# First scores behind va's copies, heads' high parts first, and three small VectorE operations behind the first gates

### What does this kernel compute?

```python
h = rmsnorm(x, g_pre_ffn1[l])
x = x + 0.5 * rmsnorm(swiglu(h, w_gu1[l], w_down1[l]), g_post_ffn1[l])
h = rmsnorm(x, g_pre_mix[l])
qa, ka, va, qd, kd, vd, ga, gb = jnp.split(h @ w_in[l], cuts, axis=-1)
...
lam = (jnp.exp(jnp.dot(lambda_q1[l], lambda_k1[l])) - jnp.exp(jnp.dot(lambda_q2[l], lambda_k2[l])) + lambda_init)
oa = diff_attention(qa, ka, va, lam)      # 8 heads, two softmax maps each: p0 - lam * p1
oa = (rmsnorm(oa, g_subln[l]) * (1.0 - lambda_init)).reshape(B, S, DA_V_W)
...                                       # od: windowed attention with qd, kd, vd
merged = jax.nn.sigmoid(ga) * (oa @ w_proj_a[l]) + jax.nn.sigmoid(gb) * (od @ w_proj_b[l])
...                                       # second block: rglru uses softplus(-rg_lambda)
```

### Which lines change?

It has three parts. The semaphore for the value copies is split in two, and TensorE's first scores wait for va's four copies, its first gate tile for vd's four. ScalarE's list has the eight high parts of the heads ahead of the high parts of the first three `proj_a` chunks and of the sigmoids, and no longer behind them. In VectorE's list the two one-column products of the lambda vectors and one operation on 16 columns move from ahead of the first MLP's gates to behind the second of them. No operation is added or taken away.

```diff
--- before.py
+++ after.py
@@ -342,7 +342,7 @@
         silu_ready, act_ready = sem("silu_ready"), sem("act_ready")
         act_gated, act_hi = sem("act_gated"), sem("act_hi")
         qk_ready = sem("qk_ready")
-        v_copied, gate_copied = sem("v_copied"), sem("gate_copied")
+        va_copied, vd_copied, gate_copied = sem("va_copied"), sem("vd_copied"), sem("gate_copied")
         da_scores, da_nbias, da_exp, da_mixed = sem("da_scores"), sem("da_nbias"), sem("da_exp"), sem("da_mixed")
         da_turned, da_tcopied, da_out, ot_ready = sem("da_turned"), sem("da_tcopied"), sem("da_out"), sem("ot_ready")
         dl_scores, dl_nbias, dl_exp, dl_prob = sem("dl_scores"), sem("dl_nbias"), sem("dl_exp"), sem("dl_prob")
@@ -731,7 +731,7 @@
             act_e.wait_ge(chunk_done, START["vd"])
             act_e.wait_ge(r_kept, 2)
             for b in range(4):
-                A(va[:, b // 2, (b % 2) * 512:(b % 2 + 1) * 512], ps[:, b, :], ACT.Copy, scale=rstd_t[:, b // 2:b // 2 + 1]).then_inc(v_copied, 1)
+                A(va[:, b // 2, (b % 2) * 512:(b % 2 + 1) * 512], ps[:, b, :], ACT.Copy, scale=rstd_t[:, b // 2:b // 2 + 1]).then_inc(va_copied, 1)
 
             hi_to(START["gates"] + 2)
 
@@ -787,12 +787,12 @@
 
             act_e.wait_ge(sub_var, 1)
             A(sub_root_t, sub_root_t, ACT.Sqrt).then_inc(sub_std, 1)
+            for hd in range(DA_H):
+                act_e.wait_ge(oa_ready, hd + 1)
+                A(oa_parts[:, 0, hd, :], oa[:, hd, :], ACT.Copy).then_inc(oa_hi, 1)
             hi_to(START["proj_a"] + 2)
             act_e.wait_ge(gate_copied, 13)
             A(sg[:, 0:13, :], sg[:, 0:13, :], ACT.Sigmoid).then_inc(sg_ready, 1)
-            for hd in range(DA_H):
-                act_e.wait_ge(oa_ready, hd + 1)
-                A(oa_parts[:, 0, hd, :], oa[:, hd, :], ACT.Copy).then_inc(oa_hi, 1)
             act_e.wait_ge(gate_copied, 2 * KT)
             A(sg[:, 13:16, :], sg[:, 13:16, :], ACT.Sigmoid).then_inc(sg_ready, 1)
             for n in range(KT):
@@ -1123,11 +1123,8 @@
                     link(V.tensor_scalar(angq, angq, math.pi / 2, None, ALU.add))
                     V.tensor_scalar(ang, ang, col("rope_sign"), None, ALU.mult).then_inc(rope_arg, 2)
 
-            for n in (1, 2):
-                V.tensor_tensor(small[:, n - 1:n], col(f"lambda_q{n}"), col(f"lambda_k{n}"), ALU.mult).then_inc(lam_prod, 1)
-
             lam = cols[:, COL["rg_lambda_2"]:COL["rg_lambda_2"] + 16]
-            V.scalar_tensor_tensor(small[:, 32:48], lam, -1.0, lam, ALU.mult, ALU.max).then_inc(lam_e, 1)
+
             def filter_angle(layer, piece):
 
                 if piece == 0:
@@ -1161,6 +1158,9 @@
                 one(f * FT + 2, base + 4, 1)
                 plain = 2
                 if f == 0:
+                    for n in (1, 2):
+                        V.tensor_tensor(small[:, n - 1:n], col(f"lambda_q{n}"), col(f"lambda_k{n}"), ALU.mult).then_inc(lam_prod, 1)
+                    V.scalar_tensor_tensor(small[:, 32:48], lam, -1.0, lam, ALU.mult, ALU.max).then_inc(lam_e, 1)
                     for m in range(2, 12):
                         lo(base + 3 * m + 1)
                         if m < 5:
@@ -1237,7 +1237,7 @@
             dve.wait_ge(chunk_done, START["gates"])
             for b in range(4):
                 c0, cn = (b % 2) * 512, (512, 256)[b % 2]
-                V.tensor_scalar(vd[:, b // 2, c0:c0 + cn], ps[:, 4 + b, 0:cn], rstd_t[:, b // 2:b // 2 + 1], None, ALU.mult).then_inc(v_copied, 1)
+                V.tensor_scalar(vd[:, b // 2, c0:c0 + cn], ps[:, 4 + b, 0:cn], rstd_t[:, b // 2:b // 2 + 1], None, ALU.mult).then_inc(vd_copied, 1)
 
             def gate_scale(n):
 
@@ -1961,7 +1961,7 @@
                             for m, (a, b) in enumerate(((0, hi_part(c)), (0, ring_lo[:, c % NS, :]), (1, hi_part(c)))):
                                 ins = M(ps[:, b0 + 2 * t + n, 0:w], h_parts[a][:, k, tokens], b[:, n * 512:n * 512 + w], start=(k == 0 and m == 0), stop=(k == KT - 1 and m == 2))
                     ins.then_inc(chunk_done, 1)
-            pe.wait_ge(v_copied, 8)
+            pe.wait_ge(va_copied, 4)
 
             def da_score(hd):
                 if hd >= 2:
@@ -1993,6 +1993,8 @@
             for hd in range(DA_H):
                 if hd + 1 < DA_H:
                     da_score(hd + 1)
+                if hd == 0:
+                    pe.wait_ge(vd_copied, 4)
                 gate_tile(hd)
                 if hd:
                     da_values(hd - 1)
```

### What did one profiled run look like?

One profiled execution on the slowest core, in us unless ns is written; L12 is line 12 of the kernel. 1 busy time (PEld: TensorE's weight loads), 2 busy tenths in 40 slices (PEclk: granted clock), 3 DMA queues, 4 the chain that ended last, 5 costly groups with the idle time before them and its releaser, 6 DMA issues.

```text
span 1832.2 us, 37956 instructions
## 1 busy us (share of the span) xinstructions
PE 1781.4 (97%) x14134; PEld 1714.4 (94%) x14134; DVE 1192.1 (65%) x2236; ACT 844.5 (46%) x1294; POOL 826.5 (45%) x337
## 2 busy tenths in 40 slices
PE   8999999999999999999998999999999999999997
PEld 8999987788899998977998999999999999999997
DVE  6775675575355657747574999999995555544444
ACT  5444532455564445685444555544433333334443
POOL 4666585742766665700006789300014444444442
PEclk9999999999999999999998999999999999999998
DMA  7655453622445553533554555433345555555553
GB/s 248 220 181 186 143 178 113 194 93 84 161 148 184 184 186 112 185 126 103 167 181 149 172 185 178 158 130 130 128 139 184 183 183 183 183 184 184 183 185 102
DMA packets 83908, 297.69 MB, mean 162 GB/s; under 512 B 10244, under 2 KB 12709, under 8 KB 83558
## 3 DMA queue, kind: packets, MB, share of 16 engines
q1 hardware_dynamic: 81664, 290.82, 48.3%
q10 hardware_dynamic: 2150, 5.57, 0.9%
HBM read 295.30 MB, written 1.05 MB: 162 GB/s over the span
## 4 chain that ended last, share of the span: by engine, by line
PE 63%; issue 15%; POOL 12%; DVE 6%; ACT 1%; DMA 1%; POOLq 0%; SPq 0%; DVEq 0%; ACTq 0%
PE ps L1749 18%; PE ps L1751 18%; PE ps L1750 18%; POOL ring_lo L512 12%; PE ps L2261 2%; PE ps L1962 2%; DMA ring<-in_stream 1%; DVE ring_lo L1097 1%; PE ps L1930 1%; PE ps L1809 1%; PE ps L1810 0%; DVE arena L1287 0%; PE ps L1972 0%; DVE small L1289 0%; DVE aux L1618 0%
## 5 line engine op out<-in xcount | busy, mean ns | idle before, releaser
L1751 PE MATMUL ps<-h_hi,ring_lo 128*128 128x256 f32 (+1 forms) x2432 | 684.9, 282 | 0.0
L512 POOL TENSOR_TENSOR ring_lo<-ring,peer_split 128x1024 fp32r<-128x1024 f32 x128 | 315.0, 2461 | 472.3 <-ACT peer_split L621 466.6
L1751 PEld LDWEIGHTS ps<-h_hi,ring_lo 128*128 128x128 f32 x2432 | 459.1, 189 | 0.0
L512 POOL TENSOR_TENSOR ring_lo<-ring,main_hi 128x1024 fp32r<-128x1024 f32 x113 | 285.3, 2525 | 207.7 <-ACT main_hi L621 200.5
L621 ACT ACTIVATE peer_split<-ring 128x1024 fp32r<-128x1024 f32 x256 | 270.1, 1055 | 217.1 <-PE ps L1751 217.1
L512 POOL TENSOR_TENSOR ring_lo<-ring,more_hi 128x1024 fp32r<-128x1024 f32 x87 | 225.1, 2587 | 301.1 <-ACT more_hi L621 296.7
L1749 PE MATMUL ps<-h_hi,peer_split 128*128 128x256 f32 x1024 | 292.0, 285 | 3.3 <-POOL ring_lo L512 1.9
L1749 PE MATMUL ps<-peer_split 128*128 128x256 f32 x1024 | 289.3, 283 | 0.1
L1751 PE MATMUL ps<-peer_split,ring_lo 128*128 128x256 f32 x1024 | 288.8, 282 | 0.0
L1750 PE MATMUL ps<-peer_split 128*128 128x256 f32 x1024 | 287.9, 281 | 0.0
L1750 PE MATMUL ps<-h_lo,peer_split 128*128 128x256 f32 x1024 | 287.4, 281 | 0.0
(11 more groups left out here) (380 smaller groups left out, 3744.7 us busy)
## 6 DMA issues: line engine op xcount, KB each, us to landing
ring<-in_stream SPq DMA_DIRECT2D x550, 512.0 KB, 3.4
arena<-in_decay ACTq DMA_DIRECT2D x1, 1536.0 KB, 8.4
x<-in_x SPq DMA_DIRECT2D x4, 256.0 KB, 5.4
arena<-in_keys ACTq DMA_DIRECT2D x1, 1024.0 KB, 5.6
out<-h SPq DMA_DIRECT2D x4, 256.0 KB, 2.3
aux<-in_dft ACTq DMA_DIRECT2D x1, 816.0 KB, 9.0
aux<-in_idft ACTq DMA_DIRECT2D x1, 768.0 KB, 6.9
arena<-in_mask ACTq DMA_DIRECT2D x1, 768.0 KB, 6.6
```

Source lines behind the costliest of these rows:

```text
L512: nc.gpsimd.tensor_tensor(ring_lo[:, c % NS, :], ring[:, c % NS, :], hi_part(c).bitcast(F32), ALU.subtract).then_inc(lo_pool, 1)
L1751: return M(out, w_lo, parts[0], start=False, stop=stop, skip_group_check=True)
```

### How fast was the old version?

| what | value |
|---|---|
| median of three executions | 1830.99 us |
| profiled execution, its own time | 1834.0 us |
| span of the profile | 1832.2 us |
| TensorE busy, share of the span | 1781.4 us, 97% |
| VectorE busy | 1192.1 us, 65% |
| ScalarE busy | 844.5 us, 46% |
| GpSimd busy | 826.5 us, 45% |
| mean granted TensorE clock | 0.988 |
| HBM traffic | 162 GB/s |

### What happened to the run time?

New time over old: 0.9968, so close to no change.

The changed kernel takes 1824.99 us (median of nine runs, 1823.3 to 1827.37) against 1830.99 us (nine runs, 1830.02 to 1836.65). The ratio is 0.9968 with a 95% interval of 0.9959 to 0.9977: 5.9 us faster, between 4.2 and 7.5 us. The forecast was 1825.4 us. The sum was met, but one of its three terms has the wrong sign, and the traces put the other two higher than forecast.

The account below looks back on a forecast made before the run. The prediction took TensorE, busy for 97% of the span, to bound the kernel, so only its closing gaps save time. Terms 2.3 + 1.2 + 2.15 = 5.65 us gave 1825.4 us, range 1823.4 to 1828.0 us.

Parts of the forecast that it names:

- First gates: At the first MLP's gates: moving three small VectorE operations behind the second gate closes TensorE's 2.30 us wait, gain 2.3 us.
- The moved operations: VectorE's two one-column products, 2.44 us ahead of the first gate scaling: as long behind the second gate, but delaying no matmul.
- First scores: First scores run beside the vd copies; head 0's mix comes 1.65 us earlier, gain 1.2 us, from between 0.6 and 1.65.
- Heads' high parts: Ahead of the branch-b projection: high parts follow each head's scaling, low parts are ready earlier, 2.15 us wait closes, gain 2.15 us.
- way to a slower kernel: Chunks' low parts give back two advances; gap ahead of transposes halves clock over 3 us: about 1832.5 us; chance of slower 0.03.

### Why the total came out right and the terms did not

The main cause of the 5.9 us is that two waits of TensorE went away, at the first gates and ahead of the first attention's projection, and with them the halved clock that often followed. With the three small operations moved and nothing else, the kernel was 4.0 us faster (ratio 0.9978, 0.9968 to 0.9988); with the heads' high parts first and nothing else, 3.8 us faster (0.9979, 0.9968 to 0.9989). The third part, the early first scores, works against them: alone it measured 1.0006 (0.9995 to 1.0016), and the change without it was 8.1 us faster than the kernel before, against 5.9 us with it. The intervals of the last two overlap; that the early scores lose rests on the traces.

- **First gates, forecast 2.3 us for the closed wait: right in kind, by the traces too small.** The wait of 2.30 us closed as argued. The term left out what the clock does behind such a wait: in two of three traces that still had it, the granted clock stood at 0.50 for some 3 us behind it (from 26.6 to 29.8 us in the kernel before). A small product of the hyena filter inside the first MLP starts at 55.7, 55.8 and 54.5 us with the wait and at 51.6 to 52.5 us in the five traces without it, 3.3 us on the mean. The measured 4.0 us has an interval of 2.2 to 5.8 us, so the times alone leave the forecast's 2.3 us standing.
- **The moved operations, forecast to take as long in their new place: wrong, without effect.** They took 2.44 us before only because one started beside a GpSimd subtraction and ended with it (23.01 and 22.99 us). Moved, they take 0.22 us.
- **First scores, forecast 1.2 us gain, of 1.65 us by which head 0's mix would come earlier: the step that failed.** The forecast saw that the gap would move ahead of the first transposes, and took the clock there as a discount on the gain. The traces show a loss of 2.1 us on the mean: the stretch from the last product of va and vd to the first windowed score takes 49.9 and 50.1 us with the early scores and 47.5 to 48.2 us without. Two things were missed. First, the earlier start put VectorE's bias of head 0, 4 columns, beside a GpSimd subtraction, where it took 1.40 us instead of 0.17 us, so the transposes, which wait for the mix, came only 0.6 us earlier relative to the last product of va and vd (9.3 instead of 9.9 us), not 1.65 us. Second, before the change TensorE ran its slow microseconds on scores and a gate tile that had slack behind them, since VectorE's chain was the longer one; the halved clock cost only 0.4 to 0.7 us there (47.5 us in the trace where the clock didn't fall, 47.9 to 48.2 us where it did). After the change the slow pace lasts longer, 0.50 over 361.4 to 367.0 us against 361.0 to 364.4 us before, and falls on transposes and scores that nothing else hides: 40.6 us from the transposes to the first windowed score instead of 38.0 us. Filling the new gap with 14 useless products kept the clock at 1.00 and brought this back to 38.0 us and the whole stretch to 47.4 us, which shows, in one trace, that the clock is what costs. The kernel then took 1822.9 us (ratio 0.9959, 0.9944 to 0.9974), whose interval overlaps the changed kernel's. Even so the early scores gained nothing: with the old order and full clock the stretch was 47.5 us.
- **Heads' high parts, forecast 2.15 us for the closed wait: right in kind, by the traces too small.** The wait of 2.15 us closed and nothing was given back. (The measured 3.8 us has an interval of 2.0 to 5.9 us, so here too the size rests on the traces.) The stretch from `proj_b` to the first merged product fell from 32.7, 33.7 and 33.7 us to 29.8 us in five traces, by 3.6 us on the mean. In two of the three traces with the wait the clock was lower behind it; in the third, the kernel before, 0.8 us remain beside the wait: 0.3 us of them is a wait for a low part of GpSimd that the changed kernel doesn't have there, and the rest is open.

By the traces the terms are 3.3, -2.1 and 3.6 us, 4.8 us together, inside the measured 4.2 to 7.5 us. The forecast's 2.3 + 1.2 + 2.15 came near because two terms too small and one of the wrong sign cancelled: that the total was met is luck. The rest of the profile's difference of 9.4 us between the two spans isn't shown to be the change's: 2.3 us of it arise between 869 and 983 us, where no line was touched and the clock was 0.96 before and 0.98 after.

The forecast's way to a slower kernel had one mechanism right, a clock halved for over 3 us by the gap ahead of the transposes, but its other half, an advance given back by late low parts of the chunks, did not happen.

### What carries over to other kernels?

Price a wait of TensorE by its length and by what runs behind it: here the halved clock cost 0.4 to 0.7 us under VectorE's longer chain, where it lasted over 3 us, and 2.6 us on TensorE's own list, where it lasted over 5 us. An edit that moves a gap and doesn't close it can lose, so ask which work will stand right behind the new gap. If an operation on a few columns takes microseconds, compare its end with the end of what GpSimd is doing before calling it slow.

### What did the runs show of the hardware?

- VectorE stood still for GpSimd until GpSimd's operation ended. Four places bear on the change (end of VectorE's operation against end of GpSimd's): 23.01 against 22.99 us in the kernel before, 357.29 against 357.26 us in the changed kernel, 359.38 against 359.37 us with GpSimd's operation held back, and, before the change, the first head's low part, which began at 463.85 us, took 1.23 us instead of 0.41 us, and ended 0.3 us behind GpSimd's 464.80 us. The stalled operations read SBUF only, products, subtractions and a scaling by a constant; scalings and splits with an input in PSUM ran beside GpSimd at their normal 0.42 to 0.70 us. Not every operation on SBUF alone is stopped: in the kernel before, a MAX8 over 128x128 elements took 0.29 us beside GpSimd's subtraction of 993.68 to 996.05 us, as long as alone. It goes both ways: where VectorE's subtraction of 128x1024 elements started first, in the kernel before, it kept its 1.22 us, and GpSimd's took 3.44 us instead of 2.40 us:

```profile
82.16 1.22 DVE L1097 TENSOR_TENSOR ring_lo<-ring,more_hi 128x1024 fp32r<-128x1024 f32 x1
82.20 3.44 POOL L512 TENSOR_TENSOR ring_lo<-ring,more_hi 128x1024 fp32r<-128x1024 f32 x1 [0.17 <-ACT more_hi L621]
```

- At the three places of the change, over all traces, the granted clock fell to its lower level (1.2 GHz) behind seven of ten waits of 2.15 to 2.36 us, and behind all three of 3.2 to 3.6 us that were left empty. The same wait at the first gates, 2.3 us, was followed by the fall in two traces and not in a third, so one trace can't price it, and several are needed. The Trainium skill, TensorE: Matmul & The Clock Gate, part 1, has the clock go between 1.2 and 2.4 GHz by how busy TensorE has been; the 0.50 and 1.00 of these rows agree.
